# Projections, gMLP and the first norm reordered by token tile in a two-layer mixer kernel on eight cores

## What was changed

Four things are changed together. (1) The rope tables: the angle in turns is reduced once (three VectorE passes), the sine is taken of it, its absolute value replaces it, and the cosine is sin(pi/2 - 2 pi |r|); VectorE does the passes of both widths first, ScalarE does the second width (`dtab`) in the last tile's part, and neither engine waits for the parameters first. (2) The norm of x for the first layer becomes tokens (`xq` squares, `xs` column sums, `xr` root, `xo` output) in the order of the mixer, one tile ahead of use, with eight square buffers of its own. (3) The mixer's first part goes tile by tile: k, q, v, then `gv` and `u` of the tile; `rsd` comes in halves, six of the `gl` are done in the last tile, and the `mm` follow `cga` two tokens behind; the last two `mm` and the block gate (`gm`, `gt`) move among attention's steps. (4) The two `end` steps of the first layer move from the end of STEPS into the first tile's part of the second layer.

```diff
-            kq = [(k, t) for t in range(NT) for k in ("k", "q", "v")]
+            def norm_x(t, kinds):
+                return [(k, t) for k in kinds]
+            first = norm_x(0, ("xq", "xs", "xr", "xo")) + [("lam",)]
+            for t in range(NT):
+                if t + 1 < NT:
+                    first += norm_x(t + 1, ("xq",))
+                first += [("p0", "a", 0, "k", t), ("proj", "a", 0, "k", t), ("p0", "a", 0, "q", t), ("proj", "a", 0, "q", t), ("rot", "a", 0, "k", t)]
+                first += [("v0", "a", 0, t), ("vp", "a", 0, t), ("rot", "a", 0, "q", t)]
+                if t + 1 < NT:
+                    first += norm_x(t + 1, ("xs", "xr", "xo"))
+                else:
+                    first += [("dtab",)]
+                if t == 0:
+                    first.append(("end", 0))
+                if t == 2:
+                    first.append(("rsd", 0))
+                first += [("gv", 2 * t), ("gv", 2 * t + 1), ("u", t, 0)]
+                if t == 3:
+                    first += [("gl", n) for n in range(6)]
+                first += [("u", t, 1)]
+                if t == 0:
+                    first.append(("end", 1))
+            first += [("wsb",), ("rsd", 1)]
+            (km, *gms), gts = gate_part(0)
+            mixes = [("mm", t, cc) for t in range(NT) for cc in range(2)]
+            norms = [("gl", n) for n in range(6, 16)]
+            for n, tok in enumerate([("cga", cc, t) for cc in range(2) for t in range(NT)]):
+                first += [tok] + norms[2 * n:2 * n + 2]
+                if n == 5:
+                    first.append(km)
+                if n >= 2:
+                    first.append(mixes[n - 2])
...
-            first = [("lam",)] + rope_part("a", 0, kq)
-            gms, gts = gate_part(0)
-            window = [("gv", n2) for n2 in range(8)] + [("u", t, cc) for t in range(NT) for cc in range(2)]
-            window[2:2] = [gms[0]]
-            window[5:5] = [gms[1]]
-            window[8:8] = [gts[0], gms[2]]
-            window[13:13] = [gts[1]]
-            window += [("wsb",), ("rsd",)]
-            gl = [("gl", n) for n in range(16)]
-            for n, tok in enumerate([("cga", cc, t) for cc in range(2) for t in range(NT)]):
-                window += [tok, gl[2 * n], gl[2 * n + 1]]
-                if n % 2 == 1 and n > 1:
-                    window += [("mm", n // 2 - 1, 0), ("mm", n // 2 - 1, 1)]
-            first += window
...
-            fill["a", 0] = [("mm", 3, 0), ("mm", 3, 1)] + proj_part("d", 0) + []
+            fill["a", 0] = proj_part("d", 0)
...
+                for k, tok in enumerate(mixes[6:]):
+                    slots[2 * k].append(tok)
+                for k, qt in enumerate((2, 3)):
+                    chain(6 * k, (("gm", 0, qt), ("gt", 0, qt)), (0, 4))
...
         def act_tables(e, which):
-            dst = rope if which == 0 else ropeD
-            for k, tab in ((1, "S"), (0, "C")):
-                e.wait_ge(*rtab.at(which, tab))
-                e.activation(out=dst[:, k, :], in_=ropev, func=AF.Sin, scale=2 * math.pi * (1 - 1e-6)).then_inc(*tabs.tick(which, tab))
+            src, dst = ((ropev, rope), (ropek.bitcast(F32), ropeD))[which]
+            e.wait_ge(*rtab.at(which, "r"))
+            e.activation(out=dst[:, 1, :], in_=src, func=AF.Sin, scale=2 * math.pi * (1 - 1e-6)).then_inc(*tabs.tick(which, "S"))
+            e.wait_ge(*tabs.at(which, "S"))
+            e.activation(out=src, in_=src, func=AF.Abs).then_inc(*tabs.tick(which, "abs"))
+            e.wait_ge(*tabs.at(which, "abs"))
+            e.activation(out=dst[:, 0, :], in_=src, func=AF.Sin, scale=-2 * math.pi * (1 - 1e-6), bias=lt[:, 7:8]).then_inc(*tabs.tick(which, "C"))
...
         def tensor_program(e):
             e.wait_ge(*ld_c.at("c"))
-            for t in range(NT):
-                pe_norm(e, 0, "x", t, ring_fill.take())
...
         def scalar_program(e):
+            act_tables(e, 0)
             e.wait_ge(*ld_p.at())
-            act_tables(e, 0)
-            for t in range(NT):
-                act_first_norm(e, t)
-            act_tables(e, 1)
...
         def vector_program(e):
+            e.memset(lt[:, 7:8], math.pi / 2).then_inc(*rtab.tick("half"))
+            e.wait_ge(*ld_pos.at())
             e.wait_ge(*ld_f.at())
+            dve_tables(e, 0)
+            dve_tables(e, 1)
             e.wait_ge(*ld_p.at())
             e.wait_ge(*ld_c.at("c"))
-            dve_tables(e, 0)
-            for t in range(NT):
-                dve_norm_out(e, 0, "x", t)
-            dve_tables(e, 1)
...
         def pe_dense(e, l):
-            for n, (kind, t, i) in enumerate(STEPS):
+            for n, (kind, t, i) in enumerate(STEPS[:-2]):
...
+            if kind == "end" and l > 0:
+                pe_norm_pieces(e, l - 1, STEP_OF["end", 0, a[0]])
...
         def gpsimd_program(e):
             e.dma_start(out=cmat, in_=cmat_d[:, :]).then_inc(*ld_c.tick16("c"))
-            e.wait_ge(*ld_c.at("c"))
             for i in range(8):
                 pool_half(e, 0, i)
```

More of the change, by code:

```diff
@@ L293, in build @@
         tile_(ph, "on_ws", 4096)
-        xst = [tile_(ph, "xst%d" % i, 8 * 512).rearrange("p (c s) -> p c s", c=8) for i in range(2)]
+        xsqs = tile_(ph, "xsqs", 8 * 512, BF16).rearrange("p (c s) -> p c s", c=8)
+        tile_(ph, "on_u", 2048)
+        xst = [tile_(ph, "xst0", 8 * 512).rearrange("p (c s) -> p c s", c=8)]
+        tile_(ph, "on_rope", 9728)
+        xst.append(tile_(ph, "xst1", 8 * 512).rearrange("p (c s) -> p c s", c=8))
         ph.close()
@@ L395, in build @@
         LAST_OF = {ph_: max(i for i, st in enumerate(ATT) if st[:2] == ph_) for ph_ in PHASES}
[L397 to L409, removed]
         def gate_part(c):
@@ L438, in proj_part @@
                 return out
-            first = [("lam",)] + rope_part("a", 0, kq)
-            gms, gts = gate_part(0)
-            window = [("gv", n2) for n2 in range(8)] + [("u", t, cc) for t in range(NT) for cc in range(2)]
-            window[2:2] = [gms[0]]
-            window[5:5] = [gms[1]]
-            window[8:8] = [gts[0], gms[2]]
-            window[13:13] = [gts[1]]
-            window += [("wsb",), ("rsd",)]
-            gl = [("gl", n) for n in range(16)]
-            for n, tok in enumerate([("cga", cc, t) for cc in range(2) for t in range(NT)]):
-                window += [tok, gl[2 * n], gl[2 * n + 1]]
-                if n % 2 == 1 and n > 1:
-                    window += [("mm", n // 2 - 1, 0), ("mm", n // 2 - 1, 1)]
-            first += window
             fill = {}
-            fill["a", 0] = [("mm", 3, 0), ("mm", 3, 1)] + proj_part("d", 0) + []
+            fill["a", 0] = proj_part("d", 0)
             fill["d", 0] = proj_part("a", 1)
             fill["d", 0] += [("dc", 0, t, i) for t in range(NT) for i in range(8)]
-            fill["a", 1] = proj_part("d", 1) + []
+            fill["a", 1] = proj_part("d", 1)
             fill["d", 1] = [("dc", 1, t, i) for t in range(NT) for i in range(8)]
@@ L592, in build @@
         ROPE_AT = {key: i for i, key in enumerate(ROPES)}
-        SQS = [(0, "x", t, c) for t in range(NT) for c in range(8)]
+        SQS = []
         RSS = [(0, "x", t) for t in range(NT)]
@@ L607, in sq_slot @@
         def sq_slot(*key):
+            if key[1] == "x":
+                return xsqs[:, key[3], :]
             return sq[5] if key[1:] == ("d1", NT - 1, 0) else sq[SQ_AT[key] % 5]
@@ L962, in pe_token @@
             kind, a = tok[0], tok[1:]
+            if kind == "end" and l > 0:
+                pe_norm_pieces(e, l - 1, STEP_OF["end", 0, a[0]])
+            if kind == "xs" and l == 0:
+                pe_norm(e, 0, "x", a[0], ring.take())
             if kind in ("p0", "proj"):
@@ L1101, in act_first_norm @@
                     e.wait_ge(*ld_xst[t % 2].at(t))
-                if sq_free(0, "x", t, c):
-                    e.wait_ge(*sq_free(0, "x", t, c))
+                if t > 0:
+                    e.wait_ge(*nstat.at(0, "x", t - 1, c))
                 e.activation(out=sq_slot(0, "x", t, c), in_=xst[t % 2][:, c, :], func=AF.Square).then_inc(*xnsq.tick(t, c))
-            act_norm_rs(e, 0, "x", t)
         def act_tables(e, which):
-            dst = rope if which == 0 else ropeD
-            for k, tab in ((1, "S"), (0, "C")):
-                e.wait_ge(*rtab.at(which, tab))
-                e.activation(out=dst[:, k, :], in_=ropev, func=AF.Sin, scale=2 * math.pi * (1 - 1e-6)).then_inc(*tabs.tick(which, tab))
+            src, dst = ((ropev, rope), (ropek.bitcast(F32), ropeD))[which]
[5 more added lines that the diff above has]
+            e.activation(out=dst[:, 0, :], in_=src, func=AF.Sin, scale=-2 * math.pi * (1 - 1e-6), bias=lt[:, 7:8]).then_inc(*tabs.tick(which, "C"))
         def act_zcopy(e, l, *a):
@@ L1135, in act_exp @@
                 x_gone(e, l, 3)
+            elif ATT_AT[st] == 0:
+                e.wait_ge(*st_rope[1].at())
             if p_free(l, st):
@@ L1155, in act_token @@
             kind, a = tok[0], tok[1:]
```

(45 more changed lines are left out.)

## The program it belongs to

```python
cos_a, sin_a = rope_tables(positions, HEAD_DIM)        # 64
cos_d, sin_d = rope_tables(positions, DIFF_QK_DIM)     # 32
for i in range(DEPTH):                                 # 2
    h = rms_norm(x, pre_mix_norm[i])
    z_a, z_b, z_c, z_d = jnp.split(h @ w_in[i], [3 * GW, 5 * GW, 7 * GW], axis=-1)
    out_a = rms_norm(moba_attention(rope(q), rope(k), v))           # from z_a
    # spatial gating, from z_b: u, v = split(gelu(z_b)); v = layer_norm(v)
    # u * (tril(ws) @ v + bs)
    out_b = rms_norm(spatial_gating(z_b, ...))
    out_c = rms_norm(conformer_conv(z_c, ...))                      # GLU, 31 taps, norm, pointwise
    out_d = diff_attention(...)                                     # from z_d, rope on 32
    y = jnp.concatenate([out_a, out_b, out_c, out_d], axis=-1) @ w_out[i]
    x = x + rms_norm(y, post_mix_norm[i])
    g, val = jnp.split(causal_dwconv(rms_norm(x, pre_ffn_norm[i]) @ w_up[i], ...), 2, axis=-1)
    x = x + rms_norm((gelu(g) * val) @ w_down[i], post_ffn_norm[i])
    gate = sigmoid(rms_norm(x, pe_gate_norm[i]) @ w_pe_gate[i])
    x = x + gate * (p[i] @ w_pe_proj[i])
```

## Where the time went without the edit

| | |
|---|---|
| time, median of 3 | 2613.71 us (2610.13 to 2690.18) |
| the profiled execution's own time | 2612.06 us |
| its span (slowest core) | 2610.5 us |
| spans of the 8 cores | 2592.6 to 2610.5 us |
| PE busy | 2193.5 us, 84% |
| VectorE (DVE) busy | 1446.1 us, 55% |
| ScalarE (ACT) busy | 1400.4 us, 54% |
| GpSimd (POOL) busy | 929.3 us, 36% |
| chain that ended last | PE 50%, DVE 15%, issue 13%, ACT 8%, POOL 8%, DMA 5% |

### Its profile

The page is one execution under the profiler, slowest core; times in us unless marked ns, Lnnn a source line. Parts: engine busy times, 40 slices in busy tenths (PEclk is TensorE's granted clock), DMA queues, the critical chain, the costliest instruction groups (busy, mean ns, idle before and its releaser), DMA issues.

```text
span 2610.5 us, 40375 instructions; the slowest of 8 cores (2592.6 to 2610.5 us)
## 1 busy us (share of the span) xinstructions
PE 2193.5 (84%) x11344; PEld 1014.5 (39%) x11344; DVE 1446.1 (55%) x2194; ACT 1400.4 (54%) x2195; POOL 929.3 (36%) x939
## 2 busy tenths in 40 slices
PE   1587788878869999999967788987796899999998
PEld 0343444433324433444425344443332344344443
DVE  4554553544567483838355556245636848465746
ACT  3325577778554453636242365777764537263633
POOL 2213322233733340626323224023446316152623
PEclk8798999999989999999988898999998899999999
DMA  6223434632125435443361243335211354444435
GB/s 178 69 45 51 75 64 61 111 68 73 52 76 160 139 130 158 140 143 114 127 183 41 35 78 56 79 58 108 66 73 55 97 178 138 156 146 133 143 99 182
DMA packets 59888, 270.10 MB, mean 103 GB/s; under 512 B 7360, under 2 KB 9152, under 8 KB 54624
## 3 DMA queue, kind: packets, MB, share of 16 engines
q1 hardware_dynamic: 46672, 210.30, 24.8%
q0 software_dynamic: 13008, 57.22, 13.7%
HBM read 305.83 MB, written 57.67 MB: 139 GB/s over the span
## 4 chain that ended last, share of the span: by engine, by line
PE 50%; DVE 15%; issue 13%; ACT 8%; POOL 8%; DMA 5%; DVEq 0%; ACTq 0%; POOLq 0%; SPq 0%
PE psp L1048 10%; PE psp L1058 10%; PE psp L867 6%; PE psp L886 5%; PE psp L936 4%; POOL yt L1783 3%; PE psp L1069 3%; DVE tap L1627 3%; DVE hT_sb L1613 3%; PE psp L1037 2%; POOL fT L1796 2%; ACT P L1138 2%; PE psp L804 2%; DMA wdns<-wdn_s 2%; PE psp L826 2%
## 5 line engine op out<-in xcount | busy, mean ns | idle before, releaser
L1048 PE MATMUL psp<-hT_sb,wups 128*128 128x512 bf16 x2816 | 651.1, 387 | 51.6 <-DVE tap L1629 48.7
L1138 ACT ACTIVATE P<-psp 128x1024 bf16<-128x1024 f32 x480 | 417.0, 892 | 227.7 <-PE psp L869 140.4
L1048 PEld LDWEIGHTS psp<-hT_sb,wups 128*128 128x128 bf16 x2816 | 273.3, 99 | 416.0 <-issue 119.9
L1058 PE MATMUL psp<-fT,wdns 128*128 128x512 bf16 x1408 | 320.5, 384 | 19.3 <-DMA wdns<-wdn_s 14.9
L1627 DVE SCALAR_TENSOR_TENSOR tap<-psp,pv_sb,tap 128x511 f32<-128x511 f32 x352 | 262.0, 744 | 84.2 <-ACT tap L1331 79.1
L1331 ACT ACTIVATE tap<-psp,pv_sb 128x512 f32<-128x512 f32 x352 | 268.6, 775 | 39.3 <-PE psp L1048 37.0
L1629 DVE SCALAR_TENSOR_TENSOR tap<-psp,pv_sb,tap 128x510 f32<-128x510 f32 x352 | 263.5, 749 | 38.0 <-DVE tap L1627 1.8
L1796 POOL TENSOR_TENSOR fT<-tap 128x512 bf16<-128x512 f32 x176 | 225.9, 1285 | 124.4 <-ACT tap L1336 105.0
L1257 ACT ACTIVATE sq<-psp 128x512 bf16<-128x512 f32 x128 | 76.3, 596 | 324.9 <-PE psp L1058 285.0
L1619 DVE TENSOR_SCALAR yt<-psp,pv_sb 128x512 f32<-128x512 f32 x96 | 71.9, 748 | 310.6 <-ACT sq L1257 310.5
L867 PE MATMUL psp<-Qm,Kd 128*128 128x512 bf16 (+3 forms) x640 | 186.2, 362 | 50.6 <-ACT P L1138 34.5
(11 more groups left out here) (170 smaller groups left out, 3041.0 us busy)
## 6 DMA issues: line engine op xcount, KB each, us to landing
wups<-wup_s SPq DMA_DIRECT2D x176, 512.0 KB, 3.4
wdns<-wdn_s SPq DMA_DIRECT2D x64, 704.0 KB, 4.4
wup_s<-w_up POOLq DMA_DIRECT2D x44, 512.0 KB, 7.1
wgs<-wgt_s SPq DMA_DIRECT2D x32, 512.0 KB, 4.0
wdn_s<-w_down POOLq DMA_DIRECT2D x16, 704.0 KB, 7.1
ws<-w_in POOLq DMA_DIRECT2D x40, 256.0 KB, 5.5
xst<-xT SPq DMA_DIRECT2D x4, 2048.0 KB, 12.4
x<-xT SPq DMA_DIRECT2D x4, 2048.0 KB, 10.2
```

The source lines that it names most:

```text
L1048: i = e.matmul(pair[:, gi, :], lhsT=wups[n % 3][:, kc, gi, :], rhs=hT[:, kc, sl(t)], start=kc == 0, stop=kc == 7)
L1058: i = e.matmul(bank, lhsT=wdns[n % 2][:, j, :], rhs=fT[:, j, :], start=j == 0, stop=j == NJ - 1)
L1138: e.activation(out=p_slot(st)[:, :, c0:512], in_=PS.of("s", l, *st)[:, :, c0:512], func=AF.Exp, scale=0.125 if st[0] == "a" else DSCALE).t ...
```

## Forecast, written ahead of the run

Where the change acts, the prediction took chains, not TensorE's work, to bound the kernel. Its terms, 50 + 11 + 20 - 6 = 75 us won and reaching the end, gave a forecast of 2538 us, range 2508 to 2568.

## On the chip

The kernel now needs 2.3% less time.

The change made the kernel faster: 2551.99 us against 2626.65 us (medians of four), ratio 0.9767 (95% interval 0.9739 to 0.9795). The ratio leaves out disturbed runs, which the medians hold. From the 2613.71 us shown above that is 61 us (54 to 68).

The account below looks back on a forecast made before the run.

Parts of the forecast that it names:

- Projections near 48 us instead of 99, 50 us won: Start of layer one: projections begin after one normed tile, near 48 us instead of 99, winning 50 us.
- The four terms I gave: Start: positions at about 14 us, three VectorE passes 9, two sines and absolute value 7, one tile's norm 16.
- The sums of the other norms add 5 us: Layer one, before the first scores: sums of the other three norms add 5 us to TensorE.
- Interleaving hides 16 of 25 idle us in layer one: Layer one, projections to first scores: interleaving hides 16 of 25 idle us; net 11 after the norm sums.
- 20 us of layer two: Layer two, last gate to first scores: 20 of about 30 idle us won, with `end` behind the first projections.
- Gates, two mixes and table switches give back 6 us: Gate and two mixes moved into attention give back 4 us, more ScalarE table switches 2.
- The conv projections run back to back, no gain beyond waits: Conv projections: already back to back, 120 matmuls in 26.06 us, so no gain there beyond waits.
- The way to a slower kernel: In-order engines wait for each other every tile, gates disturb attention: about 2625 us; chance of slower 0.03.
- the 25 us per tile of that case: Slower case: engines sharing each tile among norm, rope and gelu cost 25 us more per tile in layer one, 15 in layer two.

## Review

### Why the kernel became 61 us faster, and which terms of the forecast were off

**The main cause.** TensorE used to idle ahead of and between the projections of both layers, and that idle time was filled; hardly any engine's work became less. Up to the first attention scores of layer one the kernel gained 54.5 us, and 18.7 us more between the last gate matmul of layer one and the first scores of layer two (117.2 us became 98.5). Attention's first phases (from the first scores to those of the second chunk) gave 10.6 us back, and the stages behind them hardly changed: 65.1 us by the medians of the traces' ends, 61 us (54 to 68) by the times. With everything ahead of the mixer put back alone (old tables, waits and norms), the kernel took 2581.47 us, ratio to before 0.989 instead of 0.9767, so the new start is worth some 30 us. With gMLP's projections alone put back behind k, q and v of all tiles it took 2576.3 us, ratio 0.9864, so their place is worth some 25 us. With the border alone put back, the first v projection of layer two came 13.6 us later, and the end 11.1.

**What the old start held up.** With the four norms alone put back ahead of the first projection, the first v projection came 25.0 us later, the first scores 12.6 and the end 16.3. That leaves 30.7 of the 55.7 us won at the first v projection to the tables and the early waits. The tables start 10.4 us earlier, since VectorE no longer waits for the parameters. Some 20 us more lie in the second tables: before, TensorE had done the first tile's k and q projections at 78 us and then stood for 20.76 us, because ScalarE, in order, made the second tables before it copied the first of these results (timeline before, of PE and of ACT):

```profile
74.23 3.88 PE L804 MATMUL psp<-hT_sb,ws 128*128 128x512 bf16 x16
98.87 0.59 PE L813 MATMUL psp<-zb,cmat_sb 128*128 128x512 bf16 x1 [20.76 <-ACT zb L1120]
```

```profile
94.81 1.91 ACT L1111 ACTIVATE ropeD<-ropev 128x2048 bf16<-128x2048 f32 x1 [5.21 <-DVE ropev L1370]
98.14 1.07 ACT L1120 ACTIVATE zb<-psp 128x512 bf16<-128x512 f32 x2
```

No run moves the second tables alone from there, so this share is read from the traces and not measured by itself.

**The two large parts nearly add up.** The new start with gMLP's projections behind k, q and v of all tiles reaches the first scores at 171.7 us, 33 us ahead of the 204.6 before. The old start with the tile order reaches them at 185.9 us, 19 ahead. That is 52 in sum, and together it is 54.5, so little of the gain hangs on having both. What gMLP's projections fill is seen in TensorE's waits: the tiles are normed at a pace of some 17 us each, and a tile's k, q and v alone don't fill that. With gMLP's projections behind all tiles TensorE waited 27.0 us for three norm outputs, against 6.5 us in the changed kernel.

**"Projections near 48 us instead of 99, 50 us won."** Right in mechanism and a little low. They run on from 36.84 us instead of 99.25, and the first v projection comes 55.7 us earlier. Tables began at 7.95 us, where I had put the positions' arrival at 14. The four terms I gave (14, 9, 7 and 16 us) also add up to 46 and not 48.

**"The sums of the other norms add 5 us."** This is the term that was mis-sized. The norms of tiles 2 to 4 and the second tables, moved into the stage between the first v projection and the first scores, cost it 18.6 us: it takes 107.3 us with them and 88.7 us with the old start. I counted TensorE's column sums alone, and these came out near it: by the medians of the cores TensorE is busy for 88.4 us of the stage instead of 82.2. But it also stands idle for 18.3 us instead of 6.4. That is waits on other engines: 6.5 us for norm outputs, and the hold-up by the second tables' passes on ScalarE, which sit ahead of the last gelus (with them moved behind the first root the stage was 102.2 us, 5.1 shorter). About 2 us stay unassigned. With the norms first and the rest as changed the stage was 94.8 us. So where the old start costs 54.5 us at the first v projection, it costs only 35.9 at the first scores.

**"Interleaving hides 16 of 25 idle us in layer one."** Right: with the old start on both sides the stage went from 106.1 to 88.7 us, 17.4 us, and TensorE's idle time in it from 22.4 to 6.4 us. The figure includes the block gate's move out of the stage; no run parts the two. The sum of the three terms is 55.7 - 18.6 + 17.4 = 54.5 us at the first scores; the forecast had 50 - 5 + 16 = 61.

**"20 us of layer two."** Right: 18.7 us. TensorE's idle time fell from 25.9 to 11.8 us there, and its busy time from 91.4 to 87.5, at a mean granted clock of 0.98 instead of 0.91 (medians of the cores). Undoing the border alone loses 6.9 of the 18.7 us, undoing gMLP's place alone 7.7, measured from the last gate matmul to the first scores. The border's move removes the wait in which every engine finished the norms before it turned to the next layer; gMLP's place fills what the ropes leave idle.

**"Gates, two mixes and table switches give back 6 us."** Too small: attention's first phase grew by 4.9 us in layer one and 5.7 us in layer two. The last two mixes were among attention's fillers before as well, so they can't be the cause. With the gates ahead of attention again the phase took 76.4 us in layer one (77.3 with them inside, 72.3 before) and 78.4 us in layer two (82.9 and 77.2). The first scores came 5.5 us later in layer one, and in layer two 8.3 us later when counted from the last gate matmul. So in layer one the gates don't explain the growth, and inside attention is the better place for them: the end came 4.4 us later without it. In layer two they don't explain it by themselves either. With the old start put back, layer two has the same order as the changed kernel, with the gates inside attention, and yet its phase took 77.6 us and not 82.9. What differs between the two, by the kernels' text, is that the old start's four column sums take no turn in the rotation of six PSUM banks, so that in layer two the projections, mixes and scores meet in other banks. Where the rotation has come to the same place, in layer one of the changed kernel, the phase is 77.3 us. No run moves the rotation alone, so this cause is likely and not shown. What lengthens layer one's phase is open. The timeline shows a projection filler idle for 4.36 us behind a copy that ScalarE had queued behind exps, the gate's copies and a table load, but no run takes that apart.

**"The conv projections run back to back, no gain beyond waits."** Right, as far as the runs show. From 105 to 150 us, between the last gMLP projections and the scores, VectorE is busy for 37.41 of 45 us with row norms, mixes and key means, TensorE for 33.71. Nothing of the change made VectorE's part less, and it is likely what holds this stretch now. But no run shortens it: when ScalarE's hold-up ahead of the row norms was taken away, the first scores came only 2.7 us earlier.

**The way to a slower kernel** was in-order engines that hold each other up in each tile. The trace has that cost, but it is 1.9 to 2.4 us of wait per tile for the norm output, not the 25 us per tile of that case.

### What to carry to other kernels

A start that is 56 us shorter need not be worth 56 us: work moved from ahead of a stage into it must be charged there on every engine, and the price is read from the waits of the engine that should stay busy, and not only from that engine's added work. Leave out each large part in turn and look at what the other gives without it: here 33 and 19 us against 54.5 together, so each pays by itself. Where a phase changes its length, look first whether another kernel with the same order in it shows the same. After each gain ask which engine owns the stage's last stretch, as here VectorE may, busy for 37.41 of the last 45 us.

### What the runs showed of the hardware

ScalarE switched its function table more often, and cheaply. In the changed kernel's timeline a load stands between the end of a root and a gelu:

```profile
65.73 0.63 ACT L1115 ACTIVATE rsY<-rsY 128x512 f32<-128x512 f32 x1
66.37 1.28 ACT L1206 ACT_TABLE_LOAD   x1
67.67 1.09 ACT L1206 ACTIVATE vgl<-psp 128x512 bf16<-128x512 f32 x2
```

The trace has 65 loads after and 57 before, 7 of them between 37 and 105 us. From the root's end (65.73 + 0.63 us) to the gelu's start it is 1.31 us, the load and next to nothing else. The Trainium skill, "ScalarE: Activation LUTs", section "What ACT_TABLE_LOAD costs", gives about 1283 ns for the load, with which the row agrees, and about 2.66 us for each switch with its drain; here the measurement decides, and this switch took half of that.

VectorE's cast of a whole 128x2048 table took 2.72 us while GpSimd's memsets ran beside it, and 1.23 us a moment later with none:

```profile
10.15 2.70 POOL L1717 MEMSET Kaug<- 64x2048 bf16 x1
11.21 2.72 DVE L1396 CAST ropek<-ropev 128x2048 int32<-128x2048 f32 x1
12.80 2.88 POOL L1718 MEMSET Qa<- 64x2048 bf16 x1
...
17.94 1.23 DVE L1396 CAST ropek<-ropeD 128x2048 int32<-128x2048 f32 x1
```

The two memsets took 2.70 and 2.88 us beside it, where the one of the same size that started at 6.38 us took 1.90. The Trainium skill, "SBUF — State Buffer", section "SBUF: two separate sides", says that GpSimd and VectorE, when VectorE is in a two-port mode, share a port pair as an exclusive lock, so that one blocks while the other holds it. That both instructions grew agrees with it; whether the cast ran in such a mode, no row tells. Before the change the first cast lay beside the memsets too, and also took 2.72 us.
